# Decoding in PSUM, two query first halves first, earlier last coefficients, and the output projection's low parts on VectorE alone

## The chip, the cores and the metric

One core of one Trainium2 chip runs the whole layer. The metric is the device time of one execution in microseconds; the number given for a kernel is the median of its runs. TensorE (PE), VectorE (DVE), ScalarE (ACT) and GpSimd (POOL) each take their instructions in order and wait for one another by semaphores; SyncE (SP) issues most of the DMAs, also in order.

## What is computed

One decoder layer on 256 tokens of width 2048, in f32:

```python
h = x @ w_in + b_in                        # conf value | conf gate | B | C | sc value
a = silu(layer_norm(dwconv31(a_val * sigmoid(a_gate))))
s = sc_b * dwconv3(sc_c * sc_h)
y = concat([a, s]) @ w_out + b_out
x = layer_norm(ALPHA * x + y)              # x1
q = (x @ w_q).reshape(t, HEADS, 2, D_HALF)
s = einsum('thpc,hpnc->thpn', q, sub_keys)             # 8 heads, 2 halves, 128 keys
s1, i1 = top_k(s[:, :, 0], 16); s2, i2 = top_k(s[:, :, 1], 16)
cand = (s1[..., :, None] + s2[..., None, :]).reshape(t, HEADS, 256)
top_s, ci = top_k(cand, 16)
e1 = take_along_axis(i1, ci // 16); e2 = take_along_axis(i2, ci % 16)
coef = gelu(x . peer_u[e1 * 128 + e2]) * softmax(top_s)
f = sum over heads and picks of coef * peer_v[e1 * 128 + e2]
x = layer_norm(ALPHA * x + f)
```

The two lines with `take_along_axis` are the decode: a position in the 16 x 16 table of candidates is turned back into two key numbers.

## The kernel before

**Units.** All weights stream through the core in units of 128 x 1024 f32 (512 KB): 80 of `w_in`, 32 of `w_out` (from `U_OUT` = 80), 32 of `w_q` (from `U_Q` = 112), 256 of `peer_u` (from `U_UP` = 144, two to a tile of 128 experts) and 256 of `peer_v` (from `U_DOWN` = 400, eight to a group of 512 experts). SP loads unit u into one of four slots of `raw` (six in the last stage) once the low part of the unit that held the slot is made. ScalarE copies it to `w_hi` in the matmul's own format (L643, the high part), and then `w_lo = raw - w_hi` (the low part) is made by VectorE (L881) or by GpSimd (L560, L567). `vector_takes(u)` says which: VectorE up to `U_CONV`, then the two in turn through the output projection; GpSimd alone from `U_Q` to `U_ROUTED`; VectorE after that. TensorE multiplies high by high, low by high and high by low (L1485 to L1487; L1529 to L1531 in the output projection; L1652 to L1657 on `peer_v`). `w_hi` and `w_lo` have four slots; ScalarE makes the high part of u + 4 after unit u is used, and stands four units ahead of TensorE in its program, VectorE three.

**Output projection.** TensorE first uses the short-conv half of the mix. Meanwhile VectorE finishes the conv module's layer norm: it adds the two accumulators (L1041), sums eight tiles (L1047, L1051), makes the low parts of three units, subtracts the mean that TensorE formed (L1056), sums the squares that ScalarE made (L699; L1047 and L1051 again), makes three more, and adds eps to the variance that TensorE formed (L1062). TensorE waits for the first sums before its matmul of L1541, and for L1062 before the fourth quarter. Behind the last units VectorE adds the residual (L941), takes statistics (L945), centres and scales (L961, L967), with x1 in PSUM.

**Queries.** x1 is transposed in eight pieces (L1555), ScalarE and VectorE write its high and low parts (L723, L974). A query needs two units: the first half needs pieces of the first two quarters of x1 (the first five pieces), the second half all eight. Query 0's first half runs between the fifth and the sixth piece; its second half waits for all eight. Queries alternate between `bank[4]` and `bank[5]`. ScalarE copies a finished query to `q_t` (L740), TensorE makes the scores with `sub_keys` (L1569), ScalarE copies them to `s_all` (L730).

**Selection on VectorE.** For each of the 16 score tiles VectorE takes the top 16 (L1133 to L1137) and casts their indices (L1161); after each second one it makes the 256 candidates (L1166), takes their top 16 and copies values and positions (L1176, L1177). `rt` counts these steps. Then it decodes, for both halves and both token blocks:

```python
link_rt(tt(eq[n % 2], tab_f[...], iota16[...], ALU.is_equal))   # L1200, bf16, 128 x 2048
link_rt(tt(e, e, mine, ALU.mult))                               # L1208
link_rt(tt(e[:, :, 0:8, :], e[:, :, 0:8, :], e[:, :, 8:16, :], ALU.add))    # L1215
link_rt(tt(e[:, :, 0:4, :], e[:, :, 0:4, :], e[:, :, 4:8, :], ALU.add))     # L1217
link_rt(nc.vector.tensor_reduce(sel[:, half, b], ..., AX.X, ALU.add))       # L1219
```

The softmax's exponential is ScalarE's, at tile `EXP_AT` = 10 of the up stage; TensorE transposes the selections (L1608) in the middle of tile `SEL_AT` = 17, from where VectorE goes on (L1229). During all this GpSimd makes the low parts. From tile `GATE0` = 20 on, every third tile, TensorE makes the gates of eight tokens (L1619) from one-hot tables of VectorE's.

**Down stage.** Group g of `peer_v` is multiplied by coefficients that ScalarE (L796, L797) and VectorE (L1300, L1301) split in two. `coef_at` gives the unit at which they do this:

```python
coef_at = {down_unit(g, 0): g + 1 for g in range(GROUPS - 1)}
```

Up to group 27 a group has eight units in a row; the last four (28 to 31, from `U_LAST`) are run quarter by quarter, so each has only two units in the first quarter. VectorE also adds a gathered row of `peer_v` to `picked` at 64 units spread over the stage (L1357).

Of the kernel before, what the change touches and what calls it, by code (L numbers as in the profile page):

```python
# [5 lines left out]
P = 128  # L6
T = 256
# [52 lines left out]
U_UP = U_Q + 2 * 2 * HEADS  # L60
U_DOWN = U_UP + 2 * N_KEYS
U_END = U_DOWN + 2 * NCH * GROUPS
U_CONV = U_OUT + LEAD + 6

EXP_AT = 10
SEL_AT = 17
U_ROUTED = U_UP + 40
GATE0 = 20  # L70
# [85 lines left out]
def build(nc, x_t, x_nat, w_in, w_out, w_q, u_w, v_w, params, sub_keys, b_out, ln1_g, ln1_b, ln2_g, ln2_b, out):  # L156
# [11 lines left out]
    with ctx:  # L168
        def sb(name, shape, dt, where=ctx):
            return where.enter_context(nc.sbuf_tensor(name, shape, dt))  # L170
# [70 lines left out]
        hidx = [sb(f"hidx{i}", [P, TB, TOPK], u32, route) for i in range(2)]
        cv = sb("cv", [P, TB, TOPK], f32, route)
        cidx = sb("cidx", [P, TB, TOPK], u32, route)
        hidx_f = sb("hidx_f", [P, TB, 2 * HEADS, TOPK], bf16, route)
        tv = sb("tv", [P, TB, HEADS, TOPK], f32, route)
        tci = sb("tci", [P, TB, HEADS, TOPK], u32, route)
        tab_u = sb("tab_u", [P, 2, TB, HEADS, TOPK], u32, route)
        tab_f = sb("tab_f", [P, 2, TB, HEADS, TOPK], bf16, route)
        iota16 = sb("iota16", [P, TOPK, TOPK], bf16, route)
        eq = [sb(f"eq{i}", [P, HEADS, TOPK, TOPK], bf16, route) for i in range(2)]  # L250
# [27 lines left out]
        def parts_of(u):  # L278
# [153 lines left out]
        block = ctx.enter_context(nc.Block())  # L432


        coef_at = {down_unit(g, 0): g + 1 for g in range(GROUPS - 1)}


        split_at = {U_LAST + 2 * LAST * (j + 1) + (1 if j < NCH - 2 else 5): j for j in range(NCH - 1)}

        PER_HEAD = 2 * 11 + 2 + 12  # L440

        def wait_lo(engine, u, slot_u):

# [13 lines left out]
        @block.sync
        def _(sp):
# [48 lines left out]

            for dst, src in ((ln_g, ln1_g), (ln_b, ln1_b)):
                sp.dma_start(dst, src.to_broadcast([P, D])).then_inc(ln1_in, 16)
            stream(w_q, U_Q, 0, 2 * RAW)  # L510
            sp.wait_ge(x1_done, TB * NCH)
            sp.dma_start(x1_dram.rearrange("b p d -> p b d"), acc[:, :, :]).then_inc(x1_out, 16)
            stream(w_q, U_Q, 2 * RAW, U_UP - U_Q)
# [24 lines left out]
        def _(pool):  # L538
# [24 lines left out]
            first_loop = -(-U_CONV // RAW) * RAW  # L563
            for u in range(U_CONV, first_loop):
                if not vector_takes(u):
                    pool.wait_ge(hi_done, u + 1)
                    nc.gpsimd.tensor_tensor(w_lo[u % SPLIT][:, :], raw[:, u % RAW, :],  # L567
                                            w_hi[u % SPLIT][:, :].bitcast(f32),
                                            ALU.subtract).then_inc(lo_done[u % SPLIT], SPLIT)
            stream_rest(first_loop, U_Q)  # L570
# [61 lines left out]
        def _(act):  # L632
# [99 lines left out]
            for t in range(2 * HEADS):  # L732
                u = U_Q + 2 * t
                hi(u + HLEAD, u + HLEAD)
                if t:
                    scores_out(t - 1)
                act.wait_ge(used, USED0 + u + 2)
                if t >= 2:
                    act.wait_ge(s_ready, t - 1)
                nc.scalar.activation(q_t[t % 2][:, :], bank[4 + t % 2][:, 0:T], ACT.Copy).then_inc(qt_done, 1)  # L740
                hi(u + HLEAD + 1, u + HLEAD + 1)
# [128 lines left out]
        def _(dve):  # L870
# [258 lines left out]
            def top16(src, rest, v, idx, first):  # L1129
# [14 lines left out]
                            dve.nop(nofuse=True)  # L1144
                        step(b).then_inc(rt, 1)

            dve.wait_ge(iota_done, 2)
            nc.vector.tensor_copy(iota16[:, :, :], iota[:, 0:TOPK].unsqueeze(2).to_broadcast([P, TOPK, TOPK]))\
                .then_inc(iota_done, 1)

            for t in range(2 * HEADS):
                h, two = t // 2, t % 2
                r0 = PER_HEAD * h + 11 * two
                dve.wait_ge(s_copied, t + 1)
                dve.nop(nofuse=True)
                top16(lambda b: s_all[:, t, b * P:(b + 1) * P],
                      lambda b: srest[:, b, :],
                      lambda b, e: hv[two][:, b, 8 * e:8 * e + 8],
                      lambda b, e: hidx[two][:, b, 8 * e:8 * e + 8], r0)
                dve.wait_ge(rt, r0 + 10)  # L1160
                nc.vector.tensor_copy(hidx_f[:, :, t, :], hidx[two][:, :, :]).then_inc(rt, 1)  # L1161
                if two:
                    r1 = PER_HEAD * h + 22
# [7 lines left out]
                    top16(lambda b: cand[:, b, :, :].rearrange("p a k -> p (a k)"),  # L1171
                          lambda b: crest[:, b, :],
                          lambda b, e: cv[:, b, 8 * e:8 * e + 8],
                          lambda b, e: cidx[:, b, 8 * e:8 * e + 8], r1 + 2)
                    dve.wait_ge(rt, r1 + 12)
                    nc.vector.tensor_copy(tv[:, :, h, :], cv[:, :, :]).then_inc(rt, 1)  # L1176
                    nc.vector.tensor_copy(tci[:, :, h, :], cidx[:, :, :]).then_inc(rt, 1)  # L1177
            R = [PER_HEAD * HEADS]

            def link_rt(ins):  # L1180
# [7 lines left out]

            link_rt(nc.vector.tensor_single_scalar(tab_u[:, 0], tci[:, :, :, :], 4, ALU.logical_shift_right))
            link_rt(nc.vector.tensor_single_scalar(tab_u[:, 1], tci[:, :, :, :], 15, ALU.bitwise_and))  # L1190
            dve.wait_ge(rt, R[0])
            link_rt(nc.vector.tensor_copy(tab_f[:, :, :, :, :], tab_u[:, :, :, :, :]))
            dve.wait_ge(rt, R[0])

            dve.wait_ge(iota_done, 3)
            decodes = [(half, b) for half in range(2) for b in range(TB)]

            def matches(n):
                half, b = decodes[n]
                link_rt(tt(eq[n % 2][:, :, :, :], tab_f[:, half, b].unsqueeze(2).to_broadcast([P, HEADS, TOPK, TOPK]),  # L1200
                        iota16[:, :, :].unsqueeze(1).to_broadcast([P, HEADS, TOPK, TOPK]), ALU.is_equal))

            matches(0)
            for n, (half, b) in enumerate(decodes):
                e = eq[n % 2]
                mine = hidx_f[:, b, :, :].rearrange("p (h two) k -> p h two k", two=2)[:, :, half, :]
                dve.wait_ge(rt, R[0])
                link_rt(tt(e[:, :, :, :], e[:, :, :, :], mine.unsqueeze(3).to_broadcast([P, HEADS, TOPK, TOPK]),  # L1208
                        ALU.mult))
                product = R[0]  # L1210
                if n + 1 < len(decodes):
                    matches(n + 1)

                dve.wait_ge(rt, product)
                link_rt(tt(e[:, :, 0:8, :], e[:, :, 0:8, :], e[:, :, 8:16, :], ALU.add))  # L1215
                dve.wait_ge(rt, R[0])
                link_rt(tt(e[:, :, 0:4, :], e[:, :, 0:4, :], e[:, :, 4:8, :], ALU.add))  # L1217
                dve.wait_ge(rt, R[0])
                link_rt(nc.vector.tensor_reduce(sel[:, half, b], e[:, :, 0:4, :].rearrange("p h j k -> p h k j"),  # L1219
                                                AX.X, ALU.add))  # L1220
            dve.wait_ge(rt_exp, 1)
            link_rt(nc.vector.tensor_reduce(ssum[:, :, :], sel[:, 2], AX.X, ALU.add))
# [249 lines left out]
        def _(pe):  # L1472
# [294 lines left out]
```

## Time and profile before

| | |
|---|---|
| median of 3 runs | 1800.8 us (1800.53 to 1800.83) |
| the profiled execution's own time | 1799.76 us |
| its span, first to last instruction | 1797.9 us |
| mean granted TensorE clock | 0.997 |
| TensorE busy | 1763.0 us, 98% |
| VectorE, ScalarE, GpSimd busy | 1364.5, 853.7, 528.9 us |

Times in the views are microseconds from the span's start; an L number is a line of the kernel. A row of the timeline may join several like instructions (x3), and then its time is theirs together; the instructions of one engine overlap by about a tenth of a microsecond. A wait is the idle time of an engine before an instruction, with what ended it.

### The profile page before, as it was taken

The page shows a single profiled execution, that of the slowest core. Times are in us where ns is not written, and L with a number is a line of the kernel's source. Part 1 is how long each engine was busy: PE and PEld are TensorE (multiplying, and loading weights), DVE is VectorE, ACT ScalarE, POOL GpSimd, SP SyncE. Part 2 cuts the span into 40 slices and gives each one's busy share as a digit, 9 for nine tenths or more (in the row PEclk, how much of TensorE's full clock was granted, in tenths as well). Part 3 has the DMA queues.
Part 4 walks back from the last instruction along what each step waited for, and adds up shares of the span by engine and source line. Part 5 has one row for each costly group of instructions (what it writes and reads, how often), then busy time and mean ns, then how long its engine had stood idle before and what let it go on. Part 6 is the DMA issues. An engine that isn't in the chain of part 4 may idle for free.

```text
span 1797.9 us, 31954 instructions
## 1 busy us (share of the span) xinstructions
PE 1763.0 (98%) x12082; PEld 1618.6 (90%) x12082; DVE 1364.5 (76%) x1900; ACT 853.7 (47%) x1208; POOL 528.9 (29%) x298
## 2 busy tenths in 40 slices
PE   7999999899999999999999999999999999999997
PEld 7999987799999999999999999988888888888875
DVE  7999985599946777777776444557888888878876
ACT  5544445444444444444444444444544445454444
POOL 0000013588992000000000000134567675455301
PEclk9999999999999999999999999999999999999999
DMA  7788878778788878888888888878999999999973
GB/s 266 284 307 290 287 265 279 294 258 270 261 281 301 279 267 283 274 276 274 282 276 276 294 286 292 299 229 307 373 378 386 377 393 377 356 363 355 346 226 123
DMA packets 184098, 534.50 MB, mean 297 GB/s; under 512 B 35344, under 2 KB 35472, under 8 KB 182416
## 3 DMA queue, kind: packets, MB, share of 16 engines
q1 hardware_dynamic: 149664, 460.64, 73.1%
q0 software_dynamic: 16464, 67.68, 9.7%
q10 hardware_dynamic: 17888, 5.26, 1.2%
q8 instruction: 30, 0.49, 0.1%
q14 instruction: 52, 0.43, 0.1%
HBM read 524.50 MB, written 109.05 MB: 352 GB/s over the span
## 4 chain that ended last, share of the span: by engine, by line
PE 94%; DVE 2%; issue 1%; POOL 1%; ACT 1%; DMA 0%; POOLq 0%; DVEq 0%; SPq 0%; ACTq 0%
PE psum L1485 19%; PE psum L1486 19%; PE psum L1487 19%; PE psum L1656 7%; PE psum L1652 7%; PE psum L1657 7%; PE psum L1654 7%; PE psum L1653 7%; PE psum L1619 1%; PE psum L1529 1%; PE psum L1531 1%; PE psum L1530 1%; POOL w_lo L560 1%; PE psum L1569 0%; DMA xt_raw<-in_x_t_dram 0%
## 5 line engine op out<-in xcount | busy, mean ns | idle before, releaser
L643 ACT ACTIVATE w_hi<-raw 128x1024 fp32r<-128x1024 f32 x570 | 604.2, 1061 | 744.2 <-PE psum L1487 470.6
L1485 PE MATMUL psum<-xt_hi,w_hi 128*128 128x256 f32 x2944 | 827.9, 281 | 15.5 <-DVE xt_lo L895 9.2
L1486 PE MATMUL psum<-xt_lo,w_hi 128*128 128x256 f32 x2944 | 823.5, 280 | 0.0
L1487 PE MATMUL psum<-xt_hi,w_lo 128*128 128x256 f32 x2944 | 823.2, 280 | 0.0
L881 DVE TENSOR_TENSOR w_lo<-raw,w_hi 128x1024 fp32r<-128x1024 f32 x486 | 591.4, 1226 | 279.1 <-ACT w_hi L643 272.1
L1485 PEld LDWEIGHTS psum<-xt_hi,w_hi 128*128 128x128 f32 x2944 | 555.2, 189 | 17.4 <-issue 11.5
L1486 PEld LDWEIGHTS psum<-xt_lo,w_hi 128*128 128x128 f32 x2944 | 555.2, 189 | 0.0
L1487 PEld LDWEIGHTS psum<-xt_hi,w_lo 128*128 128x128 f32 x2944 | 555.1, 189 | 0.0
L591 POOL DMA_INDIRECT rows<-v_rows,sp_idx x64 | 110.7, 1729 | 747.1 <-DMA v_rows<-in_v_w_dram 598.8
L560 POOL TENSOR_TENSOR w_lo<-raw,w_hi 128x1024 fp32r<-128x1024 f32 x82 | 211.5, 2592 | 73.7 <-ACT w_hi L643 73.1
L1652 PE MATMUL psum<-w_hi,c_hi 128*128 128x512 f32 x504 | 199.6, 396 | 2.3 <-DVE c_both L1301 2.3
L1654 PE MATMUL psum<-w_hi,c_lo 128*128 128x512 f32 x504 | 199.3, 396 | 0.0
L1656 PE MATMUL psum<-w_hi,c_both 128*128 128x512 f32 x504 | 199.3, 396 | 0.0
L1657 PE MATMUL psum<-w_lo,c_both 128*128 128x512 f32 x504 | 199.3, 395 | 0.0
L1653 PE MATMUL psum<-w_lo,c_hi 128*128 128x512 f32 x504 | 199.3, 395 | 0.0
L1357 DVE SCALAR_TENSOR_TENSOR picked<-rows,sp_coef,picked 128x2048 f32<-128x2048 f32 x63 | 148.0, 2349 | 0.1
L643 ACT ACTIVATE w_hi<-raw_late 128x1024 fp32r<-128x1024 f32 x82 | 87.1, 1062 | 97.9 <-PE psum L1657 91.9
L1652 PEld LDWEIGHTS psum<-w_hi,c_hi 128*128 128x128 f32 x504 | 94.7, 188 | 26.4 <-DVE c_both L1301 3.6
L1656 PEld LDWEIGHTS psum<-w_hi,c_both 128*128 128x128 f32 x504 | 94.7, 188 | 23.1 <-DVE w_lo L881 0.2
L1654 PEld LDWEIGHTS psum<-w_hi,c_lo 128*128 128x128 f32 x504 | 94.7, 188 | 22.9
L1657 PEld LDWEIGHTS psum<-w_lo,c_both 128*128 128x128 f32 x504 | 94.7, 188 | 22.9
L1653 PEld LDWEIGHTS psum<-w_lo,c_hi 128*128 128x128 f32 x504 | 94.7, 188 | 22.7
(196 smaller groups left out, 1449.8 us busy)
## 6 DMA issues: line engine op xcount, KB each, us to landing
raw<-in_u_w_dram SPq DMA_DIRECT2D x256, 512.0 KB
v_rows<-in_v_w_dram SPq DMA_DIRECT2D x192, 512.0 KB, 5.3
raw<-in_v_w_dram SPq DMA_DIRECT2D x172, 512.0 KB
raw_late<-in_v_w_dram SPq DMA_DIRECT2D x84, 512.0 KB
raw<-in_w_in_dram SPq DMA_DIRECT2D x80, 512.0 KB
raw<-in_w_out_dram SPq DMA_DIRECT2D x32, 512.0 KB
raw<-in_w_q_dram SPq DMA_DIRECT2D x32, 512.0 KB
act_spill<-stage ACTq DMA_DIRECT2D x32, 128.0 KB, 3.8
```

Of the source, the lines that this page charges most:

```text
L560: nc.gpsimd.tensor_tensor(w_lo[s][:, :], raw[:, s, :], w_hi[s][:, :].bitcast(f32), ALU.subtract).then_inc(lo_done[s], SPLIT)
L643: nc.scalar.activation(parts_of(slot_u)[0][:, :], raw_of(slot_u), ACT.Copy).then_inc(hi_done, 1)
L881: tt(lo_w[:, :], raw_of(slot_u), hi_w[:, :].bitcast(f32), ALU.subtract).then_inc(lo_done[slot_u % SPLIT], SPLIT)
L1357: i = stt(picked[:, :], rows[k % ROWS][:, :], sp_coef[:, k:k + 1], picked[:, :], ALU.mult, ALU.add)
L1485: mm(dst, hi_w[:, sl], xt_hi[:, kk, :], start=st, stop=False)
L1486: mm(dst, hi_w[:, sl], xt_lo[:, kk, :], start=False, stop=False)
L1487: i = mm(dst, lo_w[:, sl], xt_hi[:, kk, :], start=False, stop=en)
L1652: mm(v_bank(j, 0), hi_c[:, n, :], w1, start=st, stop=False)
L1653: mm(v_bank(j, 0), hi_c[:, n, :], w2, start=False, stop=False)
L1654: i = mm(v_bank(j, 0), lo_c[:, n, :], w1, start=False, stop=en)
L1656: mm(v_bank(j, 1), both_c[:, n, :], w1, start=st, stop=False)
L1657: i = mm(v_bank(j, 1), both_c[:, n, :], w2, start=False, stop=en)
```

## The change

`vector_takes` gives VectorE every unit before `U_Q`; GpSimd has none in the output projection, and its short loop there is gone. `U_ROUTED` is `U_UP` + 32. `EXP_AT`, `SEL_AT` and `GATE0` become 5, 13 and 16. The per-tile casts and the per-head copies of the selection go: the top 16 are written where they stay, and one cast serves all indices. The decode's wide tiles and its table of 0 to 15 lie in banks of PSUM in f32, in eight steps of four heads, each a compare, a multiply and one reduction over 16. The first halves of queries 0 and 1 are loaded and multiplied before either second half. The coefficients of groups 29, 30 and 31 are made at the third, fifth and seventh unit of group 27.

```diff
-U_CONV = U_OUT + LEAD + 6
-EXP_AT = 10
-SEL_AT = 17
-U_ROUTED = U_UP + 40
-GATE0 = 20
+EXP_AT = 5
+SEL_AT = 13
+U_ROUTED = U_UP + 32
+GATE0 = 16
...
+        eq = [psum[:, 2 + 2 * i:4 + 2 * i, :].rearrange("p k c -> p (k c)")
+              .rearrange("p (h j k) -> p h j k", j=TOPK, k=TOPK) for i in range(2)]
+        iota16 = bank[6][:, 0:TOPK * TOPK].rearrange("p (j k) -> p j k", j=TOPK)
+        tab_u = bank[7].bitcast(u32).rearrange("p (w b h k) -> p w b h k", w=2, b=TB, h=HEADS)
...
-        coef_at = {down_unit(g, 0): g + 1 for g in range(GROUPS - 1)}
+        coef_at = {down_unit(g, 0): g + 1 for g in range(G_LAST)}
+        for g in range(G_LAST + 1, GROUPS):
+            coef_at[down_unit(G_LAST - 1, 0) + 2 * (g - G_LAST)] = g
...
         def vector_takes(u):
-            if u < U_CONV:
-                return True
-            if U_Q <= u < U_ROUTED:
-                return False
-            return u >= U_ROUTED or u % 2 == 0
+            return u < U_Q or u >= U_ROUTED
...
-            stream(w_q, U_Q, 0, 2 * RAW)
+            for n, half_unit in enumerate((0, 2, 1, 3)):
+                load(U_Q + n, w_q[half_unit])
+                for m in range(copies_by(U_Q + n), copies_by(U_Q + n + 1)):
+                    copy_unit(m)
+            stream(w_q, U_Q, RAW, 2 * RAW)
...
-                act.wait_ge(used, USED0 + u + 2)
+                act.wait_ge(used, USED0 + (u + 2 if t else u + 3))
...
-                dve.wait_ge(rt, r0 + 10)
-                nc.vector.tensor_copy(hidx_f[:, :, t, :], hidx[two][:, :, :]).then_inc(rt, 1)
...
-                    nc.vector.tensor_copy(tv[:, :, h, :], cv[:, :, :]).then_inc(rt, 1)
-                    nc.vector.tensor_copy(tci[:, :, h, :], cidx[:, :, :]).then_inc(rt, 1)
...
+            dve.wait_ge(iota_done, 2)
+            link_rt(nc.vector.tensor_copy(iota16, iota[:, 0:TOPK].unsqueeze(2).to_broadcast([P, TOPK, TOPK])))
+            link_rt(nc.vector.tensor_copy(hidx_f[:, :, :, :], hidx[:, :, :, :]))
...
+            H4 = HEADS // 2
+            decodes = [(half, b, h) for half in range(2) for b in range(TB) for h in (0, H4)]
             def matches(n):
+                half, b, h = decodes[n]
+                link_rt(tt(eq[n % 2], tab_f[:, half, b, h:h + H4].unsqueeze(2).to_broadcast([P, H4, TOPK, TOPK]),
+                        iota16.unsqueeze(1).to_broadcast([P, H4, TOPK, TOPK]), ALU.is_equal))
...
+                link_rt(tt(e, e, mine.unsqueeze(3).to_broadcast([P, H4, TOPK, TOPK]), ALU.mult))
...
-                link_rt(tt(e[:, :, 0:8, :], e[:, :, 0:8, :], e[:, :, 8:16, :], ALU.add))
-                link_rt(tt(e[:, :, 0:4, :], e[:, :, 0:4, :], e[:, :, 4:8, :], ALU.add))
-                link_rt(nc.vector.tensor_reduce(sel[:, half, b], e[:, :, 0:4, :].rearrange("p h j k -> p h k j"),
+                link_rt(nc.vector.tensor_reduce(sel[:, half, b, h:h + H4], e.rearrange("p h j k -> p h k j"),
                                                 AX.X, ALU.add))
...
             for n in range(X1_HALF, TB * NCH):
                 transpose_x1(n)
+            stationary_unit(U_Q + 1, U_Q + 1, 0, bank[5][:, 0:T])
             pe.wait_ge(x1lo_done, 8)
-            stationary_unit(U_Q + 1, U_Q + 1, 1, bank[4][:, 0:T])
-            for t in range(1, 2 * HEADS):
+            for t in range(2):
+                stationary_unit(U_Q + 2 + t, U_Q + 2 + t, 1, bank[4 + t][:, 0:T])
+            scores(0)
+            for t in range(2, 2 * HEADS):
```

## Rows read from the trace of the kernel before

**Rows 1.** Page, part 1: busy time, share and instructions of each engine
```profile
PE 1763.0 (98%) x12082; PEld 1618.6 (90%) x12082; DVE 1364.5 (76%) x1900; ACT 853.7 (47%) x1208; POOL 528.9 (29%) x298
```

**Rows 2.** TensorE's waits: engine, line, releaser: us in all, times, longest
```profile
...
PE psum L1485 <- POOL w_lo L560: 2.7, 4, 1.1
PE psum L1652 <- DVE c_both L1301: 2.3, 3, 0.8
...
PE psum L1485 <- DVE xt_lo L974: 1.7, 1, 1.7
PE psum L1529 <- DVE lnt L1062: 1.3, 1, 1.3
...
PE psum L1541 <- DVE cacc L1051: 0.9, 1, 0.9
```

**Rows 3.** Timeline of VectorE, 255 to 274: start, us, instruction, [idle before <-releaser]
```profile
255.81 3.31 DVE L1047 TENSOR_TENSOR cacc<-cacc 128x1024 f32<-128x1024 f32 x1
259.15 1.15 DVE L1051 TENSOR_TENSOR cacc<-cacc 128x512 f32<-128x512 f32 x2
...
261.36 2.28 DVE L1056 TENSOR_TENSOR cacc<-cacc,psum 128x2048 f32<-128x2048 f32 x1
266.85 1.23 DVE L1047 TENSOR_TENSOR cacc<-cacc 128x1024 f32<-128x1024 f32 x1 [3.22 <-ACT cacc L699]
268.11 3.27 DVE L1051 TENSOR_TENSOR cacc<-cacc 128x512 f32<-128x512 f32 x2
...
273.57 0.42 DVE L1062 TENSOR_SCALAR lnt<-psum 128x256 f32<-128x256 f32 x1
```

**Rows 4.** Timeline of GpSimd, 255 to 271
```profile
255.19 2.84 POOL L567 TENSOR_TENSOR w_lo<-raw,w_hi 128x1024 fp32r<-128x1024 f32 x1 [252.63 <-ACT w_hi L643]
...
267.96 2.41 POOL L560 TENSOR_TENSOR w_lo<-raw,w_hi 128x1024 fp32r<-128x1024 f32 x1 [4.25 <-ACT w_hi L643]
```

**Rows 5.** Timeline of VectorE, 1695 to 1712: low parts, a pick, a coefficient step
```profile
1695.73 3.48 DVE L881 TENSOR_TENSOR w_lo<-raw,w_hi 128x1024 fp32r<-128x1024 f32 x3
1699.13 2.34 DVE L1357 SCALAR_TENSOR_TENSOR picked<-rows,sp_coef,picked 128x2048 f32<-128x2048 f32 x1
...
1711.18 0.69 DVE L1300 TENSOR_TENSOR c_lo<-hid,c_hi 128x512 fp32r<-128x512 f32 x1 [1.77 <-ACT c_both L797]
```

**Rows 6.** Timeline of ScalarE, 264 to 267
```profile
264.93 1.89 ACT L699 ACTIVATE cacc<-cacc 128x2048 f32<-128x2048 f32 x1
```

**Rows 7.** Stretches: us, busy us (instructions) by engine, TensorE's clock, DMA share, GB/s
```profile
512.00:540.00 28.00, 28.00 (x242) 28.00 (x241) 5.00 (x6) 10.87 (x17) 27.35 (x12) 1.00 0.90 305
1400.00:1700.00 300.00, 300.00 (x1288) 241.53 (x1287) 254.79 (x203) 149.19 (x162) 166.19 (x97) 1.00 0.96 368
```

**Rows 8.** Timeline of TensorE, 343 to 347
```profile
343.25 1.47 PE L1555 MATMUL psum<-ident,acc 128*128 128x128 f32 x12
346.46 0.38 PE L1485 MATMUL psum<-xt_hi,w_hi 128*128 128x256 f32 x1 [1.74 <-DVE xt_lo L974]
```

**Rows 9.** Timeline of GpSimd, 327 to 338
```profile
327.99 9.36 POOL L560 TENSOR_TENSOR w_lo<-raw,w_hi 128x1024 fp32r<-128x1024 f32 x4 [5.19 <-ACT w_hi L643]
```

**Rows 10.** Timeline of GpSimd, 461 to 527
```profile
461.59 2.40 POOL L560 TENSOR_TENSOR w_lo<-raw,w_hi 128x1024 fp32r<-128x1024 f32 x1 [0.34 <-ACT w_hi L643]
464.38 62.10 POOL L560 TENSOR_TENSOR w_lo<-raw,w_hi 128x1024 fp32r<-128x1024 f32 x20 [0.40 <-ACT w_hi L643]
```

**Rows 11.** Timeline of VectorE: the decode's first compare; first step behind the transposes
```profile
464.31 1.22 DVE L1200 TENSOR_TENSOR eq<-tab_f,iota 128x2048 bf16<-128x2048 bf16 x1
...
543.32 0.42 DVE L1229 CAST tab<-psum 128x256 f16<-128x256 f32 x1 [26.18 <-PE psum L1608]
```

**Rows 12.** Groups of VectorE's instructions, 350 to 520: xcount | busy us, mean ns
```profile
L1208 DVE TENSOR_TENSOR eq<-eq,hidx_f 128x2048 bf16<-128x2048 bf16 x4 | 14.0, 3492 | 0.1
...
L1215 DVE TENSOR_TENSOR eq<-eq 128x1024 bf16<-128x1024 bf16 x4 | 11.4, 2848 | 0.0
```

**Rows 13.** Timeline of VectorE, 328 to 329
```profile
328.61 0.75 DVE L961 SCALAR_TENSOR_TENSOR psum<-psum,mv,xt_raw 128x512 f32<-128x512 f32 x1
```

More of the change, by code:

```diff
@@ L240, in build @@
         hv = [sb(f"hv{i}", [P, TB, TOPK], f32, route) for i in range(2)]
[L241 to L244, printed above, removed]
+        hidx = sb("hidx", [P, TB, 2 * HEADS, TOPK], u32, route)
+        hidx_f = sb("hidx_f", [P, TB, 2 * HEADS, TOPK], f32, route)
         tv = sb("tv", [P, TB, HEADS, TOPK], f32, route)
         tci = sb("tci", [P, TB, HEADS, TOPK], u32, route)
[L247 to L250, printed above, removed]
+        tab_f = sb("tab_f", [P, 2, TB, HEADS, TOPK], f32, route)
         sel = sb("sel", [P, 3, TB, HEADS, TOPK], f32, route)
@@ L432, in build @@
         block = ctx.enter_context(nc.Block())
-        coef_at = {down_unit(g, 0): g + 1 for g in range(GROUPS - 1)}
+        coef_at = {down_unit(g, 0): g + 1 for g in range(G_LAST)}
+        for g in range(G_LAST + 1, GROUPS):
+            coef_at[down_unit(G_LAST - 1, 0) + 2 * (g - G_LAST)] = g
         split_at = {U_LAST + 2 * LAST * (j + 1) + (1 if j < NCH - 2 else 5): j for j in range(NCH - 1)}
-        PER_HEAD = 2 * 11 + 2 + 12
+        PER_HEAD = 2 * 10 + 2 + 10
         def wait_lo(engine, u, slot_u):
@@ L561, in stream_rest @@
                                                     ALU.subtract).then_inc(lo_done[s], SPLIT)
[L563 to L570, printed above, removed]
             stream_rest(U_Q, U_UP)
@@ L1145, in top16 @@
                         step(b).then_inc(rt, 1)
-            dve.wait_ge(iota_done, 2)
-            nc.vector.tensor_copy(iota16[:, :, :], iota[:, 0:TOPK].unsqueeze(2).to_broadcast([P, TOPK, TOPK]))\
-                .then_inc(iota_done, 1)
             for t in range(2 * HEADS):
                 h, two = t // 2, t % 2
-                r0 = PER_HEAD * h + 11 * two
+                r0 = PER_HEAD * h + 10 * two
                 dve.wait_ge(s_copied, t + 1)
@@ L1158, in _ @@
                       lambda b, e: hv[two][:, b, 8 * e:8 * e + 8],
-                      lambda b, e: hidx[two][:, b, 8 * e:8 * e + 8], r0)
-                dve.wait_ge(rt, r0 + 10)
-                nc.vector.tensor_copy(hidx_f[:, :, t, :], hidx[two][:, :, :]).then_inc(rt, 1)
+                      lambda b, e: hidx[:, b, t, 8 * e:8 * e + 8], r0)
                 if two:
-                    r1 = PER_HEAD * h + 22
+                    r1 = PER_HEAD * h + 20
                     dve.wait_ge(rt, r1)
@@ L1172, in _ @@
                           lambda b: crest[:, b, :],
-                          lambda b, e: cv[:, b, 8 * e:8 * e + 8],
-                          lambda b, e: cidx[:, b, 8 * e:8 * e + 8], r1 + 2)
-                    dve.wait_ge(rt, r1 + 12)
-                    nc.vector.tensor_copy(tv[:, :, h, :], cv[:, :, :]).then_inc(rt, 1)
-                    nc.vector.tensor_copy(tci[:, :, h, :], cidx[:, :, :]).then_inc(rt, 1)
+                          lambda b, e: tv[:, b, h, 8 * e:8 * e + 8],
+                          lambda b, e: tci[:, b, h, 8 * e:8 * e + 8], r1 + 2)
             R = [PER_HEAD * HEADS]
@@ L1190, in _ @@
             link_rt(nc.vector.tensor_single_scalar(tab_u[:, 1], tci[:, :, :, :], 15, ALU.bitwise_and))
+            dve.wait_ge(iota_done, 2)
+            link_rt(nc.vector.tensor_copy(iota16, iota[:, 0:TOPK].unsqueeze(2).to_broadcast([P, TOPK, TOPK])))
+            link_rt(nc.vector.tensor_copy(hidx_f[:, :, :, :], hidx[:, :, :, :]))
+            dve.wait_ge(rt, R[0] - 2)
+            link_rt(nc.vector.tensor_copy(tab_f[:, :, :, :, :], tab_u))
             dve.wait_ge(rt, R[0])
[L1192 to L1196, printed above, removed]
+            H4 = HEADS // 2
+            decodes = [(half, b, h) for half in range(2) for b in range(TB) for h in (0, H4)]
             def matches(n):
-                half, b = decodes[n]
-                link_rt(tt(eq[n % 2][:, :, :, :], tab_f[:, half, b].unsqueeze(2).to_broadcast([P, HEADS, TOPK, TOPK]),
-                        iota16[:, :, :].unsqueeze(1).to_broadcast([P, HEADS, TOPK, TOPK]), ALU.is_equal))
+                half, b, h = decodes[n]
+                link_rt(tt(eq[n % 2], tab_f[:, half, b, h:h + H4].unsqueeze(2).to_broadcast([P, H4, TOPK, TOPK]),
+                        iota16.unsqueeze(1).to_broadcast([P, H4, TOPK, TOPK]), ALU.is_equal))
             matches(0)
-            for n, (half, b) in enumerate(decodes):
+            for n, (half, b, h) in enumerate(decodes):
                 e = eq[n % 2]
-                mine = hidx_f[:, b, :, :].rearrange("p (h two) k -> p h two k", two=2)[:, :, half, :]
+                mine = hidx_f[:, b, :, :].rearrange("p (h two) k -> p h two k", two=2)[:, h:h + H4, half, :]
                 dve.wait_ge(rt, R[0])
-                link_rt(tt(e[:, :, :, :], e[:, :, :, :], mine.unsqueeze(3).to_broadcast([P, HEADS, TOPK, TOPK]),
-                        ALU.mult))
+                link_rt(tt(e, e, mine.unsqueeze(3).to_broadcast([P, H4, TOPK, TOPK]), ALU.mult))
                 product = R[0]
@@ L1214, in _ @@
                 dve.wait_ge(rt, product)
-                link_rt(tt(e[:, :, 0:8, :], e[:, :, 0:8, :], e[:, :, 8:16, :], ALU.add))
-                dve.wait_ge(rt, R[0])
-                link_rt(tt(e[:, :, 0:4, :], e[:, :, 0:4, :], e[:, :, 4:8, :], ALU.add))
-                dve.wait_ge(rt, R[0])
-                link_rt(nc.vector.tensor_reduce(sel[:, half, b], e[:, :, 0:4, :].rearrange("p h j k -> p h k j"),
+                link_rt(nc.vector.tensor_reduce(sel[:, half, b, h:h + H4], e.rearrange("p h j k -> p h k j"),
                                                 AX.X, ALU.add))
@@ L1582, in _ @@
                 transpose_x1(n)
+            stationary_unit(U_Q + 1, U_Q + 1, 0, bank[5][:, 0:T])
             pe.wait_ge(x1lo_done, 8)
-            stationary_unit(U_Q + 1, U_Q + 1, 1, bank[4][:, 0:T])
-            for t in range(1, 2 * HEADS):
+            for t in range(2):
+                stationary_unit(U_Q + 2 + t, U_Q + 2 + t, 1, bank[4 + t][:, 0:T])
+            scores(0)
+            for t in range(2, 2 * HEADS):
                 u = U_Q + 2 * t
-                if t >= 2:
-                    pe.wait_ge(qt_done, t - 1)
+                pe.wait_ge(qt_done, t - 1)
                 stationary_unit(u, u, 0, bank[4 + t % 2][:, 0:T])
```

## The prediction

> **What bounds the kernel.** I read the page's engine line first: TensorE is busy 98% of the span [rows 1], so only its idle stretches can be won. The list of TensorE's waits names them [rows 2]. Four bear on this change: 2.7 us, in four pieces, for low parts that GpSimd makes (L560); 2.3 us, three pieces of 0.8, for coefficients (L1301); 1.7 us for the low parts of x1 (L974); and 1.3 and 0.9 us in the conv module's layer norm (L1062, L1051). They sum to 8.9 us, and each change below is priced against one of them. Then I went to the timelines of those stretches, to see who was late and why.
>
> **Output projection.** Twelve low parts go from GpSimd to VectorE. In the timeline the layer norm's sums are slow only beside GpSimd: a 1024-wide sum takes 3.31 us at 255.81 and 1.23 us at 266.85; a pair of narrower ones 1.15 us at 259.15 and 3.27 us at 268.11 [rows 3]. GpSimd's subtractions at 255.19 and 267.96 overlap just the slow ones [rows 4]. With GpSimd silent both lose 2.1 us.
> The first wait (0.9) goes: the first sums end 2.1 us earlier. For the second, step by step: two more low parts (1.16 us each, from three in 3.48 us [rows 5]) now stand before the centring, but with 2.1 us won ahead of it, it starts at 261.9 instead of 261.36 and still ends (2.28 us [rows 3]) near 264.2. The square on ScalarE [rows 6], at 264.93 before, follows a high part that TensorE releases, 0.9 us earlier now; so it starts some 0.7 us earlier. The second sums win 2.1 more, and one more low part (1.2 us) stands before the step of L1062, at 273.57 before: 0.7 + 2.1 - 1.2 = 1.6 us earlier. TensorE continues on that step, so the stage gives 1.5 us with rounding. Bounds: 2.2 us if both waits vanish; a loss of 1.2 us if the sums stay slow and the extra low part alone counts. I take 1.5, since slow and fast rows of the same line differ in nothing but GpSimd. Later in the projection VectorE has one low part per unit, 1.16 us of the 2.8 us of a unit (24 matmuls; 242 take 28.0 us [rows 7]); the residual sums fit between.
>
> **Query start.** Before, TensorE did one first half, three groups of transposes (343.25), and then idled 1.74 us for x1's low parts [rows 8]. The second query's first half, a unit of 2.8 us, needs only the early tiles of x1 and now stands there. It covers the whole wait: 1.7 us. Its low part is the second of four that GpSimd made from 327.99, in 9.36 us [rows 9], so it is ready. The added wait: ScalarE's first query copy now waits for three units instead of two. Behind it in ScalarE's queue stand the next high parts, then GpSimd's low parts, then SP's loads into the freed slots. The first high part behind it starts when the third unit ends, and TensorE wants its low part after two further units, 5.6 us later; GpSimd needs 2.4 us for one [rows 10]. So it holds. The scores of query 0 come after the fourth unit rather than the third, but the start is 1.7 us earlier and a wait shorter; VectorE's first selection starts about as before. SP's four loads keep number, size and place, only their source order changes. Bounds: 1.7 and 0 (if the copy's delay reaches TensorE).
>
> **Decoding.** Once the decode begins, GpSimd's low parts go from 2.40 us (461.59) to 62.10 us for twenty, 3.1 each [rows 10], above the unit's 2.8 us [rows 7]; it falls behind and TensorE waits 2.7 us. VectorE pays too: its first comparison took 1.22 us before GpSimd started again [rows 11], but the 2048-wide products average 3.49 us and the 1024-wide sums 2.85 us [rows 12]. The new decode keeps its wide tile in PSUM, in f32. How such operations stand beside GpSimd is seen in the x1 stage: 0.75 us for 512 elements in PSUM [rows 13] while GpSimd made four low parts in 9.36 us, 2.34 each [rows 9]. Neither side is slowed. So GpSimd keeps 2.4 us, under 2.8, and the 2.7 us go. Bounds: 2.7 won, or 0 when the slowing stays.
> Is VectorE in time? 24 operations (compare, multiply, reduce, eight of each) of 1024 elements: 512 cost 0.75 us [rows 13], 1024 some 1.2 to 1.3 (1.23 in [rows 3]), so 24 x 1.25 = 30 us. The old decode ran from 464.31 to 517.1 (543.32 less the 26.18 us of idling [rows 11]), 53 us. Started at 461, as the earlier stages bring it forward by 3.2 us, it ends near 491, and the per-head copies that go make that earlier still. The transposes that wait for it move four tiles, eight units or 22 us, from 543 to 521, less 5.9 us won by then: 515. Some 24 us of slack remain, against 26 before. Exp on ScalarE also comes five tiles earlier, but VectorE hands it over before the decode begins. The remaining moves (gate start, the switch of low parts to VectorE) all shift by the same four tiles, so what follows the transposes keeps its order; VectorE takes eight more low parts. I cost them at nothing; what hides them is this idle time.
> The Trainium skill, VectorE: DVE Perf Modes, section on the perf-mode tier table, speaks against this step: a two-input operation with PSUM runs at one element a cycle, 16-bit ones in SBUF at two. Its rate holds only for the undisturbed row of 1.22 us [rows 11]; going by it alone the new decode is the slower one and relieves nobody, and the sum is 5.5 us (1795.3) instead of 8.2.
>
> **Last coefficients.** Groups 29 to 31 get theirs two units before use; each time TensorE waits 0.8 us. Moved into group 27 they are ready six units earlier, so 2.3 us go. What pays is VectorE: in group 27 it has eight low parts (8 x 1.16 = 9.3 us), three picks (2.3 each, 6.9) and now four coefficient steps instead of one (0.69 and a smaller part, some 1.1 us each, 4.4): 20.6 us [rows 5], while eight units of ten matmuls give TensorE 18.6 us (1288 in 300.0 us [rows 7]). It starts that group with its low parts two to three units ahead, so an overrun of 2 us is absorbed, barely: laying the order end to end, the low part of group 28's third unit arrives under half a microsecond before use. Bounds: 2.3 won, or 0.2 if the lead is missing. I take 2.3.
>
> **Sum.** 1.5 + 1.7 + 2.7 + 2.3 = 8.2 us. The profiled execution took 1799.76 us, 1.0 below the median of 1800.8; 1799.8 - 8.2 = 1791.6, and on the median 1792.6.
>
> **Rivals.**
> (1) GpSimd stays slowed in the decode, so the change doesn't free it: 1800.8 - 5.5 = 1795.3. For: nearly every wide operation of the old decode was slowed [rows 12]. Against: the PSUM rows [rows 9, 13].
> (2) VectorE is overloaded in group 27 and TensorE waits for low parts: 2.1 of the 2.3 come back, 1794.7. For: the 20.6 against 18.6 us. Against: its lead.
> (3) The layer norm's chain gets longer by the added low part: plus 1.2 instead of minus 1.5, 1795.3. Against: the fast and slow rows side by side [rows 3, 4].
> (4) Slower: the decode is late at the transposes, where TensorE, in order, stands still. At the 2.85 us of [rows 12] for each of 24 operations it takes 68 us, and with some 1.5 us behind it ends near 531; GpSimd then stays slow too, so TensorE is there at 518 (521 less 3.2), and 13 us are lost: 1800.8 - 5.5 + 13 = 1808. It decides from 2.5 us an operation, where the loss passes what is won. Against: twice what the PSUM rows show.
>
> **Numbers.** Chances: forecast 0.57, rival 1 0.11, rival 2 0.12, rival 3 0.08, rival 4 0.05, two or more of the first three together 0.07. A measurement tells about 0.2% (3.6 us) from no change. Forecast and rivals 1 to 3 lie more than that below 1800.8: faster 0.88; the joint cases end within it: 0.07; slower 0.05. The range: below, all waits gone (8.9 us) and one more microsecond for the profile standing under the median, 1790.9; above, past rivals 1 to 3 to where two partly meet, 1797.3.
>
> **What would show it.** Right: no TensorE wait on L560's successor, on the coefficient line or on x1's second low parts; GpSimd's low parts at 2.4 us throughout and none before the query; decode operations near 1.2 us; VectorE idle over 15 us before the transposes' result. Wrong: TensorE waits for low parts in groups 27 or 28, for the transposes' input, or longer in the layer norm; GpSimd's low parts near 3 us in the decode.

## The result and the profile after

The changed kernel takes 1790.6 us (median of 6 runs, 1789.9 to 1791.6) against 1800.7 before: 10.1 us faster, ratio 0.9944 with a 95% interval of 0.9932 to 0.9957. The forecast was 1792.6 and the range began at 1790.9, so the direction was right and the gain too small: 8.2 us forecast, 10.1 measured. The profiled execution took 1791.21 us, 8.6 less than the one before.

The page's engine line of the changed kernel, against [rows 1]:

```profile
PE 1761.0 (98%) x12082; PEld 1618.3 (90%) x12082; DVE 1338.9 (75%) x1897; ACT 853.5 (48%) x1208; POOL 467.1 (26%) x278
```

TensorE does the same 12082 matmuls. VectorE is busy 26 us less although it makes 20 more low parts. Its list of waits, all of it, against [rows 2]:

```profile
PE psum L1470 <- DVE xt_lo L890: 9.4, 1, 9.4
PE psum L1540 <- DVE acc L962: 3.6, 2, 3.0
PE psum L1470 <- issue: 2.4, 1, 2.4
PE psum L1514 <- DVE mix_lo L1030: 1.0, 1, 1.0
PE psum L1514 <- DVE lnt L1057: 0.8, 1, 0.8
PE psum L1639 <- DVE w_lo L876: 0.8, 1, 0.8
```

GpSimd's low parts, the coefficients, x1's second low parts and the first sums of the layer norm are gone from it; the step of L1057 (L1062 before) is down from 1.3 to 0.8. The entry for issue was 1.9 before; the matmul behind it starts 1.7 us earlier all the same, which is what the layer norm had won, so nothing is lost there. One entry is new: 0.8 us for a low part of VectorE's, at 1414, in group 12 of the last stage.

The timeline of VectorE in the layer norm, against [rows 3]:

```profile
255.79 1.22 DVE L1042 TENSOR_TENSOR cacc<-cacc 128x1024 f32<-128x1024 f32 x1
257.05 1.15 DVE L1046 TENSOR_TENSOR cacc<-cacc 128x512 f32<-128x512 f32 x2
258.12 2.36 DVE L876 TENSOR_TENSOR w_lo<-raw,w_hi 128x1024 fp32r<-128x1024 f32 x2
260.73 1.23 DVE L876 TENSOR_TENSOR w_lo<-raw,w_hi 128x1024 fp32r<-128x1024 f32 x1 [0.26 <-ACT w_hi L638]
261.88 2.28 DVE L1051 TENSOR_TENSOR cacc<-cacc,psum 128x2048 f32<-128x2048 f32 x1
266.14 1.23 DVE L1042 TENSOR_TENSOR cacc<-cacc 128x1024 f32<-128x1024 f32 x1 [1.98 <-ACT cacc L694]
267.40 1.15 DVE L1046 TENSOR_TENSOR cacc<-cacc 128x512 f32<-128x512 f32 x2
268.47 3.49 DVE L876 TENSOR_TENSOR w_lo<-raw,w_hi 128x1024 fp32r<-128x1024 f32 x3
271.87 0.42 DVE L1057 TENSOR_SCALAR lnt<-psum 128x256 f32<-128x256 f32 x1
```

Both slow sums are fast now (1.22 for 3.31, 1.15 for 3.27). The centring starts at 261.88 and the last step at 271.87, 1.7 us earlier than before, with the extra low parts in front of both.

VectorE's decode, by groups from 450 to 484, and GpSimd's low parts from 450 to 515, by groups too, against [rows 10, 12]; then VectorE's first step behind the transposes, from its timeline, against [rows 11]:

```profile
L1198 DVE TENSOR_TENSOR psum<-psum,hidx_f 128x1024 f32<-128x1024 f32 x8 | 9.9, 1232 | 0.3
L1190 DVE TENSOR_TENSOR psum<-tab_f,psum 128x1024 f32<-128x1024 f32 x8 | 9.8, 1220 | 0.0
L1204 DVE TENSOR_REDUCE sel<-psum 128x64 f32<-128x1024 f32 x8 | 9.8, 1219 | 0.0
```

```profile
L563 POOL TENSOR_TENSOR w_lo<-raw,w_hi 128x1024 fp32r<-128x1024 f32 x24 | 57.4, 2393 | 9.8 <-ACT w_hi L638 9.8
```

```profile
513.92 0.42 DVE L1214 CAST tab<-psum 128x256 f16<-128x256 f32 x1 [30.32 <-PE psum L1595]
```

All 24 wide operations take 1.22 to 1.23 us, GpSimd makes a low part in 2.39 us and waits for ScalarE again, and VectorE idles 30.3 us before the transposes give it work.

### The profile page after: what moved, and what is told of

Same layout as the page of the kernel before. It is cut to its first block, busy times and chain, and to the rows that moved or that the text cites. A ratio compares the mean times of both kernels' runs of the same rounds, so it can differ in the third digit from the quotient of the medians.

```text
span 1789.4 us, 31898 instructions
## 1 busy us (share of the span) xinstructions
PE 1761.0 (98%) x12082; PEld 1618.3 (90%) x12082; DVE 1338.9 (75%) x1897; ACT 853.5 (48%) x1208; POOL 467.1 (26%) x278
## 4 chain that ended last, share of the span: by engine, by line
PE 95%; DVE 2%; issue 1%; DMA 1%; ACT 1%; DVEq 0%; POOLq 0%; POOL 0%; SPq 0%; ACTq 0%
PE psum L1470 19%; PE psum L1472 19%; PE psum L1471 19%; PE psum L1643 6%; PE psum L1639 6%; PE psum L1644 6%; PE psum L1641 6%; PE psum L1640 6%; PE psum L1606 1%; PE psum L1514 1%; PE psum L1516 1%; PE psum L1515 1%; DMA raw<-in_v_w_dram 1%; DVE w_lo L876 1%; PE psum L1554 0%
## 5 line engine op out<-in xcount | busy, mean ns | idle before, releaser
L876 DVE TENSOR_TENSOR w_lo<-raw,w_hi 128x1024 fp32r<-128x1024 f32 x506 | 614.1, 1223 | 292.2 <-ACT w_hi L638 281.1
L563 POOL TENSOR_TENSOR w_lo<-raw,w_hi 128x1024 fp32r<-128x1024 f32 x64 | 153.8, 2408 | 363.2 <-ACT w_hi L638 363.1
```

The source lines that it names most:

```text
L876: tt(lo_w[:, :], raw_of(slot_u), hi_w[:, :].bitcast(f32), ALU.subtract).then_inc(lo_done[slot_u % SPLIT], SPLIT)
```

## Where the extra gain is: what one stop of TensorE costs

Three rows of the kernel before, from TensorE's timeline around the first stop for coefficients, show what the list leaves out:

```profile
1711.10 0.40 PE L1657 MATMUL psum<-w_lo,c_both 128*128 128x512 f32 x1
1712.26 0.50 PE L1652 MATMUL psum<-w_hi,c_hi 128*128 128x512 f32 x1 [0.76 <-DVE c_both L1301]
1712.60 0.40 PE L1653 MATMUL psum<-w_lo,c_hi 128*128 128x512 f32 x1
```

The listed idle time, 0.76 us, runs from the end of a matmul to the start of the next. But matmuls overlap: in the run of this stage they start every 0.233 us [rows 7] (this usual distance from start to start is called the pitch here) and each is shown with 0.40. The stop is 1.16 us from start to start, 0.93 over the pitch, and the first matmul behind it holds the second back for 0.34 instead of 0.23. One stop costs 0.93 + 0.11 = 1.04 us, not 0.76. With 256-column matmuls (0.28 shown, 0.117 apart) a stop likewise costs some 0.27 more than its idle time.

Following the same matmul in both traces, from its start before and after, gives each part's gain without the list: 1.16 and 0.53 us in the layer norm (the second stop only gets shorter, and gives just what its idle time loses), 2.0 at the query start, 3.9 through the decode (from 483 to 514) and 1.03, 1.03 and 1.02 at the coefficients. That is 1.7 + 2.0 + 3.9 + 3.1 = 10.7 us.

## The experiments: each part alone

Four kernels, each the one before with one part of the change; in that job the kernel before had a median of 1801.06 us.

**Coefficients alone.**

```diff
-        coef_at = {down_unit(g, 0): g + 1 for g in range(GROUPS - 1)}
+        coef_at = {down_unit(g, 0): g + 1 for g in range(G_LAST)}
+        for g in range(G_LAST + 1, GROUPS):
+            coef_at[down_unit(G_LAST - 1, 0) + 2 * (g - G_LAST)] = g
```

> The kernel before with the last coefficients in group 27 alone. Theory A (the wait list undercounts: a stop of TensorE costs its start-to-start time less the usual pitch, 1.16 - 0.23 = 0.93 us for each of the three stops): 2.8 to 3.1 us faster than before, about 1797.7. Theory B (a stop costs the idle time of the list, 0.76 us each, as forecast): 2.3 us faster, 1798.4. Rival 2 of the prediction (VectorE overloaded in group 27): a new TensorE wait for low parts there and at most 1 us faster.

Measured: 1797.72 us, ratio 0.9978 (0.9968 to 0.9987), 3.3 us faster. The interval alone would let 2.3 us pass, but in its trace each of the three stops gives back 1.02 to 1.03 us, so theory A holds. TensorE's waits, all of them:

```profile
PE psum L1487 <- DVE xt_lo L897: 9.3, 1, 9.3
PE psum L1557 <- DVE acc L969: 3.2, 2, 3.0
PE psum L1487 <- POOL w_lo L562: 2.7, 4, 1.1
PE psum L1487 <- issue: 1.9, 1, 1.9
PE psum L1487 <- DVE xt_lo L976: 1.7, 1, 1.7
PE psum L1531 <- DVE lnt L1064: 1.3, 1, 1.3
PE psum L1531 <- DVE mix_lo L1037: 1.0, 1, 1.0
PE psum L1543 <- DVE cacc L1053: 0.9, 1, 0.9
```

No entry for coefficients, and none for a low part of VectorE's: the overrun in group 27 is absorbed. In the changed kernel VectorE's timeline, right behind the last pick, and a row of TensorE's show how close it is:

```profile
1702.18 2.35 DVE L1342 SCALAR_TENSOR_TENSOR picked<-rows,sp_coef,picked 128x2048 f32<-128x2048 f32 x1
1704.44 4.63 DVE L876 TENSOR_TENSOR w_lo<-raw,w_hi 128x1024 fp32r<-128x1024 f32 x4
1709.67 1.23 DVE L876 TENSOR_TENSOR w_lo<-raw_late,w_hi 128x1024 fp32r<-128x1024 f32 x1 [0.60 <-ACT w_hi L638]
```

```profile
1706.15 0.40 PE L1640 MATMUL psum<-w_lo,c_hi 128*128 128x512 f32 x1
```

Four low parts go through back to back before VectorE waits for ScalarE again. The first of them takes 1.22 us and ends at 1705.66, and TensorE's first matmul on it starts 0.49 us later, at 1706.15. At the stop for a low part near 1414 that distance was 0.39, so by this measure some 0.1 us was left.

**Two query first halves alone** (the loads' order, ScalarE's wait for a third unit, TensorE's order).

```diff
-                act.wait_ge(used, USED0 + u + 2)
+                act.wait_ge(used, USED0 + (u + 2 if t else u + 3))
...
+            stationary_unit(U_Q + 1, U_Q + 1, 0, bank[5][:, 0:T])
             pe.wait_ge(x1lo_done, 8)
...
```

> The kernel before with the two query first halves first, alone. Theory A: the stop of 1.74 us idle is 1.9 us start to start, so 1.9 us faster, 1798.8. Theory B: 1.7 us. Where TensorE resumes after x1 is not moved, so the stretch at half clock there stays at 3.1 us of work in either theory.

Measured: 1799.01 us, ratio 0.999 (0.9981 to 0.9999), 2.05 us faster. The gain in its trace at the query start is 2.0 us. Both theories lie within its interval; the trace speaks for A.

**Low parts of the output projection on VectorE alone** (`vector_takes` true up to `U_Q`, GpSimd's short loop gone).

```diff
-            if u < U_CONV:
-                return True
-            if U_Q <= u < U_ROUTED:
-                return False
-            return u >= U_ROUTED or u % 2 == 0
+            return u < U_Q or u >= U_ROUTED
...
```

> The kernel before with VectorE alone on the low parts of the output projection. Theory A: the two stops in the layer norm give 1.7 us, and TensorE then resumes after x1 1.7 us earlier into a stretch at half clock that does not move with it, which takes back some 0.6: about 1.1 us faster, 1799.6, with more than 4 us of work at half clock. Rival: the stretch at half clock moves along, and all 1.7 us stay, 1799.0. Rival 3 of the prediction: slower by 1.2.

Measured: 1800.15 us, ratio 0.9997 (0.9988 to 1.0006), 0.9 us faster by the medians, which this measurement can't tell from none. In its trace the layer norm gives 1.16 + 0.52 us, as in the whole change. The stretch at half clock is looked at below.

**Decoding in PSUM and its earlier places alone** (the diff's parts on `eq`, `iota16`, `tab_u`, the copies and casts, and the constants).

```diff
-EXP_AT = 10
-SEL_AT = 17
-U_ROUTED = U_UP + 40
-GATE0 = 20
+EXP_AT = 5
+SEL_AT = 13
+U_ROUTED = U_UP + 32
+GATE0 = 16
...
```

> The kernel before with the decode in PSUM and its earlier places (exponential, transposes, gates, switch of low parts), without the other three parts. Theory A: the four stops of TensorE for GpSimd's low parts go, and give 3.9 us (start to start, with slow pieces between), 1796.8. Theory B: the 2.7 us of the list, 1798.0. Rival 1 (GpSimd still slowed): nothing. GpSimd's low parts at 2.4 us in the decode in A and B.

Measured: 1797.38 us, ratio 0.9976 (0.9966 to 0.9986), 3.7 us faster. From 483 to 514 its trace wins 3.9 us. By the trace it is theory A, and not the 2.7 of the list; the interval alone (2.5 to 6.1 us) leaves both.

The four medians add up to 3.3 + 2.05 + 0.9 + 3.7 = 9.95 us.

**The whole change again.** Nothing edited.

> The changed kernel once more, beside the parts. Theory A (the four parts add up, less what the stretch at half clock takes back): 9.5 to 10.5 us faster than before. Its profile may or may not show the stops of TensorE near 1340 to 1420 us (late low parts in the first groups of the last stage): if they come and go from run to run, they belong to no part of the change.

Measured: 1790.89 us beside 1801.61 before, 10.7 us faster, ratio 0.9938 (0.9924 to 0.9952). TensorE's list has no low part of VectorE's in this profile. The stop near 1414 came in the profile of the decode part and in three below too (the decode in SBUF, and the extra matmuls twice), and in none of the other profiles as a listed wait; the profile of the low parts has one of 0.4 us at 1335 instead, that of the old places one of 0.2 at 1338. In the first profile of the changed kernel ScalarE had waited 3.75 and 1.91 us for loads in front of it. Of three profiles of the changed kernel one has it, so it comes and goes; whether some part makes it more frequent is not shown, as the kernel before was profiled once.

## The experiments: why the decode slowed GpSimd

**The same decode in SBUF.** The wide f32 tiles and the table move, nothing else.

```diff
-        eq = [psum[:, 2 + 2 * i:4 + 2 * i, :].rearrange("p k c -> p (k c)")
-              .rearrange("p (h j k) -> p h j k", j=TOPK, k=TOPK) for i in range(2)]
-        iota16 = bank[6][:, 0:TOPK * TOPK].rearrange("p (j k) -> p j k", j=TOPK)
+        eq = [sb(f"eq{i}", [P, HEADS // 2, TOPK, TOPK], f32, route) for i in range(2)]
+        iota16 = sb("iota16", [P, TOPK, TOPK], f32, route)
...
```

> The changed kernel with the decode's two wide f32 tiles and its table of 0 to 15 in SBUF instead of PSUM, all else the same. Theory C (it is the place that frees GpSimd: a two-input operation of VectorE with both inputs in SBUF and GpSimd's subtraction hold each other up): compare and multiply near 3 us, GpSimd's low parts over 2.8 us in the decode, TensorE stops again for them, 3 to 6 us slower than the changed kernel. Rival: it is the step from bf16 to f32 and the halved width: compare and multiply at 1.2 us, GpSimd at 2.4, same time as the changed kernel.

Measured: 1793.69 us beside 1790.89 for the changed kernel in the same job, 2.8 us slower (ratios to before 0.9953, interval 0.994 to 0.9967, and 0.9938); in the trace the decode stretch loses 4.5 us. The 2.8 us are just under the 3 to 6 expected, and the runs of the two kernels don't overlap. The groups of VectorE from 440 to 520 and of GpSimd from 455 to 525, and the entry for GpSimd in TensorE's list:

```profile
L1191 DVE TENSOR_TENSOR eq<-tab_f,iota 128x1024 f32<-128x1024 f32 x8 | 26.7, 3340 | 0.0
L1205 DVE TENSOR_REDUCE sel<-eq 128x64 f32<-128x1024 f32 x8 | 15.7, 1969 | 0.0
L1199 DVE TENSOR_TENSOR eq<-eq,hidx_f 128x1024 f32<-128x1024 f32 x8 | 13.3, 1667 | 0.3
```

```profile
L564 POOL TENSOR_TENSOR w_lo<-raw,w_hi 128x1024 fp32r<-128x1024 f32 x24 | 72.4, 3051 | 0.8 <-ACT w_hi L639 0.8
```

```profile
PE psum L1471 <- POOL w_lo L564: 2.3, 8, 0.4
```

With the tiles in SBUF the compare takes 3.34 us, GpSimd's low part 3.05 (3.4 while the decode runs, 2.4 behind it), and TensorE stops eight times. So it is the place that frees GpSimd, not f32 nor the halved width: theory C. (The multiply was expected near 3 us and averages 1.67. Only the first took 3.31; a later one, at 464.75, began 0.36 us before GpSimd's running subtraction ended, and the compare behind it, at 466.12, 2.3 us before the next one did.)

The tiles are both inputs and outputs of the decode. That an output in SBUF alone does not slow VectorE is seen in the kernel before: its centring, which writes SBUF and reads one input from SBUF and one from PSUM, took 2.28 us at 261.36 [rows 3] beside this subtraction of GpSimd's, and 2.28 without one in the changed kernel. The subtraction's own 2.93 us fit the low part in front of the centring, which has both inputs in SBUF and ran until 261.44.

```profile
260.78 2.93 POOL L567 TENSOR_TENSOR w_lo<-raw,w_hi 128x1024 fp32r<-128x1024 f32 x1 [2.75 <-ACT w_hi L643]
```

The Trainium skill, SBUF — State Buffer, section Who interferes with whom, says that a VectorE instruction with two inputs in SBUF contends with a GpSimd instruction that reads SBUF, and one with at most one such input, outside the two-port performance modes, does not. This case agrees: 3.34 against 1.22 us for the compare, 3.05 against 2.39 for the subtraction.

**The old places.** The changed kernel with `EXP_AT`, `SEL_AT`, `U_ROUTED` and `GATE0` at their old values.

```diff
-EXP_AT = 5
-SEL_AT = 13
-U_ROUTED = U_UP + 32
-GATE0 = 16
+EXP_AT = 10
+SEL_AT = 17
+U_ROUTED = U_UP + 40
+GATE0 = 20
```

> The changed kernel with the exponential, the transposes, the gates and the switch of low parts back at their old tiles (10, 17, 20, 40). Theory: these places cost TensorE nothing, because VectorE is done over 20 us ahead in either: within 0.5 us of the changed kernel, and VectorE idles some 52 us before the transposes instead of 30. Rival: the earlier switch from GpSimd to VectorE matters by itself, 1 us or more slower.

Measured: 1791.8 us (1790.0 to 1794.6), ratio 0.9945 (0.9931 to 0.9959), against 1790.89 for the changed kernel beside it; the runs overlap, and its profiled execution was the faster of the two (1789.96). The medians alone leave a cost of about a microsecond open. In its trace the matmuls stand 0.49 us ahead of the same ones in the changed kernel's first trace at 480 us and again at 1290, and never under 0.36 in between, so the places cost TensorE nothing in this execution. VectorE's waits show the idle time that was expected, in two pieces, the second for the later exponential:

```profile
DVE tab L1214 <- PE psum L1595: 35.8, 1, 35.8
...
DVE ssum L1207 <- ACT sel L801: 17.5, 1, 17.5
```

## The experiments: the half clock at query 0

TensorE resumes on query 0 after x1's normalization at a granted clock of 0.5, that is 1.2 GHz, and in the first three profiles below goes back to 2.4 GHz inside this unit. The unit in the stretches view of four kernels, in this order: before, changed, low parts alone, changed with extra matmuls:

```profile
338.94:343.25 4.31, 4.31 (x24) 4.31 (x25) 3.19 (x5) 0.00 (x0) 0.00 (x0) 0.64 0.69 251
```

```profile
337.24:342.20 4.96, 4.96 (x25) 4.96 (x25) 3.19 (x5) 0.00 (x0) 0.00 (x0) 0.54 0.74 273
```

```profile
337.67:342.08 4.41, 4.41 (x25) 4.41 (x26) 3.18 (x5) 0.00 (x0) 0.00 (x0) 0.62 0.66 254
```

```profile
337.48:340.39 2.91, 2.91 (x24) 2.91 (x25) 2.91 (x5) 0.00 (x0) 0.00 (x0) 1.00 0.83 317
```

The seventh entry behind the stretch is the unit's mean granted clock. In the changed kernel's profile TensorE resumes 1.7 us earlier, but the clock rises only 0.3 us earlier (341.8 for 342.1), so the unit takes 4.96 us for 4.31: 0.65 of the 1.7 us are given back. With the low parts alone it took 4.41, so the 0.6 expected there did not show in that profile. Where the stretch falls differs from one execution to the next: in the profiles of the coefficients, the query order and the decode part, where TensorE resumes about as before, the unit took 5.27, 4.21 and 5.16 us. So it is not shown that resuming earlier costs the 0.65. In the four profiles of the parts and the first repeat the stretch lasted 6.8 us twice and 10.2 us three times.

**36 extra matmuls.** They write a bank whose content has been used, and nobody reads the result.

```diff
+            def warm(n):
+                for _ in range(n):
+                    mm(bank[6][:, 0:T], mix_hi[:, 0, 0:P], mix_hi[:, 1, :], start=True, stop=True)
+            pe.wait_ge(x1_done, 1)
+            warm(20)
             for n in range(X1_HALF):
                 transpose_x1(n)
             pe.wait_ge(keys_in, 16)
+            pe.wait_ge(x1lo_done, 1)
+            warm(16)
```

> The changed kernel with 36 extra matmuls in the x1 stage, whose result nobody reads: 20 before the first transposes and 16 before query 0's first half, in the time that TensorE idles there. Theory D (the half clock at which TensorE resumes, on 4.6 us of work, follows from that idling): the clock stays whole, and the first half takes 2.8 us instead of 5.0: some 2 us faster than the changed kernel, 1788.5. Rival: the half clock comes all the same, or the extra matmuls hold up the transposes: the same, or up to 2 us slower.

Measured: 1789.66 us beside 1790.89, ratio 0.9933 (0.9919 to 0.9946). Its timeline of TensorE in the x1 stage, the rows with extra matmuls and transposes:

```profile
328.73 2.56 PE L1546 MATMUL psum<-mix_hi 128*128 128x256 f32 x20
331.12 1.47 PE L1540 MATMUL psum<-ident,acc 128*128 128x128 f32 x12
333.17 0.66 PE L1540 MATMUL psum<-ident,acc 128*128 128x128 f32 x4 [0.58 <-DVE acc L962]
...
335.18 2.15 PE L1546 MATMUL psum<-mix_hi 128*128 128x256 f32 x16
337.48 0.38 PE L1470 MATMUL psum<-xt_hi,w_hi 128*128 128x256 f32 x1 [0.15 <-DVE xt_lo L969]
```

The clock stays at 1.00 and the unit takes 2.91 us, 2.05 less than in the changed kernel's profile, while it begins no more than 0.3 us later. Theory D holds for the stage. As the medians differ by 1.2 us and the runs overlap, both kernels ran once more, side by side.

> The changed kernel a third time, beside the next one: 1790 to 1791. No theory differs on it; it is the yardstick for the extra matmuls.

Measured: 1791.47 us, ratio 0.9941 (0.9927 to 0.9954).

> The kernel with 36 extra matmuls once more. Theory D: the whole clock in the x1 stage is worth 1.2 to 2.1 us again, so 1788.5 to 1789.7, and its ratio to the kernel before under 0.9938. Rival: the first comparison (1.2 us between medians, with runs that overlap) was scatter, and both come out the same within 0.5.

Measured: 1788.42 us, ratio 0.9923 (0.9909 to 0.9936), 3.0 us under the changed kernel beside it and just under the range expected. In its trace too the clock stays whole, and the unit takes 2.92 us. Both comparisons point the same way, by 1.2 and 3.0 us, on either side of the 2.05 us that the first trace shows; the two intervals against the kernel before still overlap. By the medians this version beats both kernels.

## Why the forecast was right in kind and too small

- **What bounds the kernel**: right. Every microsecond came out of TensorE's stops.
- **Output projection**: right. Forecast 1.5 us, the layer norm gave 1.16 + 0.53 = 1.7. The last step came 1.7 us earlier (1.6). That the centring came at 261.88 (forecast 261.9) is luck: 2.1 us won and two low parts of 1.16 give 261.6, and the rest was a wait of 0.26 us for ScalarE that was not in the reckoning. Not foreseen: the half clock took 0.65 back in the profiled execution.
- **Query start**: right, 1.7 forecast, 2.0 measured, no wait behind ScalarE's later copy.
- **Decoding**: the mechanism was right in all that could be seen: 1.22 us an operation (1.25 assumed), GpSimd at 2.39, the decode's part over by 483.6 (491), 30.3 us of idling (24 forecast). The size was off: 2.7 forecast, 3.9 measured.
- The rate that the Trainium skill gives in VectorE: DVE Perf Modes, section on the perf-mode tier table, agrees with the rows: 1024 f32 elements with PSUM in 1.22 us, against 2048 16-bit ones in SBUF in 1.22 undisturbed [rows 11]. What followed from it alone, a gain of 5.5 us, did not come.
- **Last coefficients**: right in kind, 2.3 forecast, 3.1 measured; VectorE's overrun was absorbed, as barely as laid out (under half a microsecond before use; 0.49 measured).
- **The step that failed** is the price of a stop, in every term taken from [rows 2]: "2.7 us, in four pieces", "three pieces of 0.8", "idled 1.74 us". Idle time was put as the loss. A stop costs its start-to-start time less the pitch, and the slow first matmul behind it: 1.04 for 0.76. Ten stops were counted, nine vanish and one shrinks; together they give 10.7 us in the trace and not 8.2. That the half clock's 0.65 then leaves 10.0, beside 10.1 measured, is in part chance: the two repeats were 10.7 and 10.6 us faster than the kernel before. The lower end of the range was set from the 8.9 us of the list and one more, so it inherited the error and missed by 0.3 us.
- The profiled execution's 8.6 us is less than 10.0 because that execution also has the stop near 1414 and a smaller one at 1340, which the profile before lacks (1.6 us together, by the starts of the same matmuls); in the profiles of the two repeats the same stretch costs only some 0.4 us.

## What to carry to other kernels

On an engine whose instructions overlap, price a stop from start to start less the usual pitch, and look at the instruction behind it; the listed idle time is a lower bound, and with many short stops the difference is a quarter of the gain. When VectorE and GpSimd work side by side, see that at most one input of VectorE's wide two-input operations lies in SBUF: here a slower format in PSUM beat a faster one in SBUF. Where TensorE idles just before dense work, look at the granted clock behind the gap before counting a shorter gap as won.

## What the runs showed of the hardware

- A stop of TensorE costs 0.26 to 0.29 us more than the profile's idle time, for 256 and for 512 columns alike: 0.54 and 1.33 us for 0.26 and 1.06 listed in the decode, 1.03 for 0.76 at the coefficients, 1.16 for 0.88 in the layer norm.
- The reduction over a stride of 16 f32 elements took 1.22 us from PSUM and 1.94 to 2.00 us from SBUF, in all eight cases each, beside GpSimd's subtractions in both; it was not tried without GpSimd, so the cause is open.
- The stretch at half clock after x1's idle time began between 332.8 and 335.3 us and lasted 6.8 or 10.2 us in the executions looked at; in the two with 36 matmuls that do nothing it did not come.
